# A mixture-of-experts layer with 96 slots per expert, bf16 token lists and a down bias summed per token

### Which function is being tuned?

```python
def _moe(x, router_w, router_b, wgu, bgu, wd, bd):
    ...
    logits = (jnp.einsum('td,ed->te', xt, router_w, preferred_element_type=F32) + router_b.astype(F32))
    top_v, top_e = lax.top_k(logits, TOP_K)          # TOP_K = 4 of 32
    gates = jax.nn.softmax(top_v, axis=-1)
    ...
    def _expert_block(args):
        xb, e = args
        gu = xb @ wgu[e] + bgu[e]                    # 1024 -> 2048
        gate = jnp.minimum(gu[:, :D_EXPERT], SWIGLU_LIMIT)
        up = jnp.clip(gu[:, D_EXPERT:], -SWIGLU_LIMIT, SWIGLU_LIMIT)
        hdn = (up + 1.0) * gate * jax.nn.sigmoid(gate * SWIGLU_ALPHA)
        return hdn @ wd[e] + bd[e]                   # 1024 -> 1024
    ...
    ys = ys * row_gate[:, None].astype(ys.dtype)
    out = jax.ops.segment_sum(ys, row_tok, num_segments=t + 1)[:t]

h = _layer_norm(DEEPNORM_ALPHA * h + y, ln_g[i, 0], ln_b[i, 0])
y = _moe(h, ...)
h = _layer_norm(DEEPNORM_ALPHA * h + y, ln_g[i, 1], ln_b[i, 1])
```

### What was edited?

Each expert gets S = 96 slots instead of 128. The gathered rows, the hidden rows, their turned forms and the PSUM results are 96 wide or high. The token list becomes one bf16 product: the one-hot matrix is bf16, the token number is given as two bf16 values (tile offset and position), the gate as three bf16 parts, and VectorE sums the parts out of PSUM. The down bias leaves the loop: in the prologue the gates are turned, a float32 matmul of gates (512 x 32) by `bd` (32 x 1024) gives each token's bias sum, and VectorE forms the initial rows `ALPHA * h1 + bias sum`, which ScalarE formed as `ALPHA * h1` before. The nine matmuls that ran during the first gather are gone. A further pass follows if an expert has over 96 tokens.

```diff
+S = 96
+MC = 96
-SIZES = range(40, 100, 4)
+SIZES = range(40, S, 4)
-WARM, WARM_AGAIN = 12, 9
+WARM = 12
+PARTS = 3
...
-        hot = sb("hot", [P, NT, P])
-        val = sb("val", [P, NT, 2])
+        hot = sb("hot", [P, NT, S], BF16)
+        val = sb("val", [P, NT, 2 * PARTS], BF16)
...
+        def turn_slots(src):
+            for k in range(KD):
+                last = nc.tensor.transpose(ps_t[:, k // 4, (k % 4) * S:(k % 4 + 1) * S],
+                                           src[:, k * P:(k + 1) * P], ident[0:S, 0:S])
+            return last
...
-                nc.tensor.matmul(ps_gu[:, n, :], xt_high[:, k, :], high[:, s, cols], start=False, stop=False)
-                nc.tensor.matmul(ps_gu[:, n, :], xt_high[:, k, :], low[:, s, cols], start=False, stop=False)
+                nc.tensor.matmul(ps_gu[0:MC, n, :], xt_high[:, k, :], high[:, s, cols], start=False, stop=False)
+                nc.tensor.matmul(ps_gu[0:MC, n, :], xt_high[:, k, :], low[:, s, cols], start=False, stop=False)
...
-        def down_bias(dst=ps_y):
-            for n in range(2):
-                last = nc.tensor.matmul(dst[:, n, :], three16[:], d_bias[:, n * BANK:(n + 1) * BANK],
-                                        start=True, stop=False)
-            return last
...
-            def start_sum(t):
-                nc.scalar.activation(z[:, t, :], h1[:, t, :], ACT.Copy, scale=ALPHA).then_inc(h1_scaled, 1)
...
-                nc.vector.tensor_copy(slot_e, listed).then_inc(gidx_ready, 1)
+                nc.vector.tensor_reduce(slot_e, listed, AX.X, ALU.add).then_inc(gidx_ready, 1)
...
+            def sum_start(t):
+                dve.wait_ge(bias_summed, t + 1)
+                src = (ps_gu[:, 0:2], ps_gu[:, 2:4], ps_y[:], ps_gu[:, 0:2])[t].rearrange("p b n -> p (b n)")
+                nc.vector.scalar_tensor_tensor(out=h1[:, t, :], in0=h1[:, t, :], scalar=ALPHA, in1=src,
+                                               op0=ALU.mult, op1=ALU.add).then_inc(sum_ready, 1)
...
+            low_part(0, (GU, 0))
+            dve.wait_ge(hot_used, 2)
+            nc.vector.tensor_reduce(slot[0:S, 0, 1:2], listed[:, 1:2, :], AX.X, ALU.add).then_inc(gates_ready, 1)
+            dve.wait_ge(h1_stored, 16 * NT)
+            sum_start(0)
+            low_part(0, (GU, 1))
+            sum_start(1)
+            low_part(0, (GU, 2))
+            sum_start(2)
+            sum_start(3)
...
-            pe.wait_ge(db_landed, 16)
-            warm(WARM_AGAIN)
+            for t in range(NT):
+                if t == NT - 1:
+                    pe.wait_ge(sum_ready, 1)
+                dst = (ps_gu[:, 0:2], ps_gu[:, 2:4], ps_y[:], ps_gu[:, 0:2])[t]
+                for n in range(2):
+                    last = nc.tensor.matmul(dst[:, n, :], gate_t[:, t * P:(t + 1) * P],
+                                            down_rows[:, n * BANK:(n + 1) * BANK], start=True, stop=True)
+                last.then_inc(bias_summed, 1)
             pe.wait_ge(xg_landed, 16)
             pe.wait_ge(most_ready, 2)
-            turn(ps_t, xg[:]).then_inc(xg_turned, 1)
+            turn_slots(xg[:]).then_inc(xg_turned, 1)
```

More of the change, by code:

```diff
@@ L89 @@
 C_SLOT = C_ID + P
-C_EXP = C_SLOT + P
+C_EXP = C_SLOT + S
 C_TOK = C_EXP + E
-C_SPARE = C_TOK + NT
+C_SPARE = C_TOK + 2
 C_UP = C_SPARE + 1
@@ L108, in shape_constants @@
     c[:, C_ID:C_ID + P] = np.eye(P)
-    c[:, C_SLOT:C_SLOT + P] = i + 1
+    c[:, C_SLOT:C_SLOT + S] = i[0:S] + 1
     c[:, C_EXP:C_EXP + E] = np.arange(E)
-    c[:, C_TOK:C_TOK + NT] = i[:, None] + P * np.arange(NT) - ABSENT
+    c[:, C_TOK] = i
     c[:, C_SPARE] = SEQ + i
@@ L159, in trunk @@
         place = sb("place", [P, NT, E])
-        value = sb("value", [P, NT, E, 2])
+        gate = sb("gate", [P, NT, E])
+        gate_rest = sb("gate_rest", [P, NT, E])
+        value = sb("value", [P, NT, E, 2, PARTS], BF16)
         tri16 = sb("tri16", [P, P], BF16)
@@ L211, in trunk @@
         low = sb("low", [P, RING, UW], F32R)
[L212 to L221, removed]
+        xt_high = sb("xt_high", [P, KD, MC], F32R)
+        xt_low = sb("xt_low", [P, KD, MC], F32R)
+        ht_high = sb("ht_high", [P, KD, MC], F32R)
+        ht_low = sb("ht_low", [P, KD, MC], F32R)
+        xt = sb("xt", [P, KD, S])
+        ht = sb("ht", [P, KD, S])
+        glu = sb("glu", [S, F])
+        up = sb("up", [S, F])
+        y = sb("y", [S, D])
+        place_x = sb("place_x", [P, NT, NX])
+        over = sb("over", [1, NX])
+        seq_f = sb("seq_f", [1, NX])
+        slot_x = sb("slot_x", [P, 2])
         ident = cst[:, C_ID:C_ID + P]
@@ L257, in trunk @@
         h1_ready = sem("h1_ready")
-        h1_scaled = sem("h1_scaled")
+        down_rows_landed = sem("down_rows_landed")
+        gates_ready = sem("gates_ready")
+        gates_turned = sem("gates_turned")
+        gates_copied = sem("gates_copied")
+        gate_parts = sem("gate_parts")
+        bias_summed = sem("bias_summed")
+        sum_ready = sem("sum_ready")
         h1_stored = sem("h1_stored")
@@ L309, in trunk @@
         x_listed = sem("x_listed")
+        x_slot = sem("x_slot")
         x_gidx = sem("x_gidx")
@@ L348, in turn @@
             return last
+        def turn_slots(src):
[3 more added lines that the diff above has]
+            return last
+        turned_slots = ps_t[:, :, 0:4 * S]
         def gate_up_bias():
             for n in range(4):
-                last = nc.tensor.matmul(ps_gu[:, n, :], three16[:], gu_bias[:, n * BANK:(n + 1) * BANK],
+                last = nc.tensor.matmul(ps_gu[0:MC, n, :], three16[:, 0:MC], gu_bias[:, n * BANK:(n + 1) * BANK],
                                         start=True, stop=False)
@@ L358, in gate_up @@
             for n in range(4):
-                last = nc.tensor.matmul(ps_gu[:, n, :], xt[:, k, :], gu_ring[:, k, n * BANK:(n + 1) * BANK],
+                last = nc.tensor.matmul(ps_gu[0:S, n, :], xt[:, k, :], gu_ring[:, k, n * BANK:(n + 1) * BANK],
                                         start=False, stop=(k == KD - 1))
@@ L381, in down @@
             for n in range(2):
-                last = nc.tensor.matmul(ps_y[:, n, :], ht[:, k, :], wd_ring[:, k, n * BANK:(n + 1) * BANK],
-                                        start=False, stop=(k == KD - 1))
+                last = nc.tensor.matmul(ps_y[0:S, n, :], ht[:, k, :], wd_ring[:, k, n * BANK:(n + 1) * BANK],
+                                        start=(k == 0), stop=(k == KD - 1))
             return last
@@ L390, in down_parts @@
                     at = (k % 2) * D + n * BANK
-                    nc.tensor.matmul(dst[:, n, :], hid_high[:, k, :], high[:, s, at:at + BANK],
-                                     start=False, stop=False)
-                    nc.tensor.matmul(dst[:, n, :], hid_high[:, k, :], low[:, s, at:at + BANK],
+                    nc.tensor.matmul(dst[0:MC, n, :], hid_high[:, k, :], high[:, s, at:at + BANK],
+                                     start=(k == 0), stop=False)
+                    nc.tensor.matmul(dst[0:MC, n, :], hid_high[:, k, :], low[:, s, at:at + BANK],
                                      start=False, stop=False)
@@ L396, in down_parts @@
                     at = (k % 2) * D + n * BANK
-                    last = nc.tensor.matmul(dst[:, n, :], hid_low[:, k, :], high[:, s, at:at + BANK],
+                    last = nc.tensor.matmul(dst[0:MC, n, :], hid_low[:, k, :], high[:, s, at:at + BANK],
                                             start=False, stop=(k == KD - 1))
@@ L526, in _ @@
             largest = sp.value_load(most[0:1, 0:1], min_val=0, max_val=SEQ)
-            with sp.If(largest > P):
+            with sp.If(largest > S):
                 sp.wait_ge(x_tables, 1)
@@ L690, in iteration @@
                         gated().then_inc(glu_ready, 1)
-            act.wait_ge(bias_stored, 32 * NB)
-            act.wait_ge(small_cast, 6)
-            for k in range(RING):
+            act.wait_ge(bias_stored, 16 * NB)
+            act.wait_ge(small_cast, 7)
+            high_part(0, (GU, 0))
+            act.wait_ge(gates_turned, 1)
+            nc.scalar.activation(gate_t[:], ps_gu[0:E, 3, :], ACT.Copy).then_inc(gates_copied, 1)
+            for k in range(1, RING):
                 high_part(0, (GU, k))
-            act.wait_ge(h1_stored, 16 * NT)
+            for t in range(NT - 1):
+                store_sum(t)
             act.wait_ge(ranked, 1)
             act.wait_ge(xg_turned, 1)
[L700 to L704, removed]
+            copy_turned(xt_high[:, :, 0:S], turned_slots).then_inc(xt_high_ready, 1)
+            store_sum(NT - 1)
+            act.dma_start(acc_dram[SEQ:SEQ + P, :], h1[:, 0, :]).then_inc(acc_stored, 16)
             iteration(0)
@@ L721, in _ @@
             act.wait_ge(y_free, E)
-            weigh(slot[:, E - 1, 1:2], ps_gu[:, 0:2, :]).then_inc(y_ready, 1)
+            weigh(slot[0:S, E - 1, 1:2], ps_gu[0:S, 0:2, :]).then_inc(y_ready, 1)
             act.wait_ge(most_ready, 2)
```

(129 more changed lines are left out.)

186 lines of the change are left out of this document (65 added, 121 removed).

### What does the profiler show before the change?

One profiled execution on the slowest core, in us unless ns is written; L12 is line 12 of the kernel. 1 busy time (PEld: TensorE's weight loads), 2 busy tenths in 40 slices (PEclk: granted clock), 3 DMA queues, 4 the chain that ended last, 5 costly groups with the idle time before them and its releaser, 6 DMA issues.

```text
span 1299.1 us, 18211 instructions
## 1 busy us (share of the span) xinstructions
PE 1236.6 (95%) x5791; PEld 1010.9 (78%) x5856; DVE 1100.9 (85%) x806; ACT 883.1 (68%) x547; POOL 165.8 (13%) x108
## 2 busy tenths in 40 slices
PE   9879999999999999999999999999999999999980
PEld 6757888888888888888888888888888888888860
DVE  4748898888888898888888988888888988888865
ACT  3426777777777777777777777777777777777751
POOL 1120001111111001111111011111110011111112
PEclk8779999999999999999999999999999999999995
DMA  9768999999999999999999999999999999999723
GB/s 358 273 224 300 356 355 344 368 374 355 327 346 396 352 341 375 370 352 353 346 353 368 351 362 352 341 363 357 362 374 342 366 358 349 367 364 330 281 75 137
DMA packets 88121, 435.70 MB, mean 335 GB/s; under 512 B 12911, under 2 KB 14959, under 8 KB 55334
## 3 DMA queue, kind: packets, MB, share of 16 engines
q1 hardware_dynamic: 75824, 414.02, 85.1%
q0 software_dynamic: 8928, 17.02, 5.8%
q10 hardware_dynamic: 3350, 4.44, 1.0%
HBM read 419.90 MB, written 16.01 MB: 336 GB/s over the span
## 4 chain that ended last, share of the span: by engine, by line
PE 93%; DMA 3%; DVE 2%; issue 1%; ACT 0%; SPq 0%; POOLq 0%; ACTq 0%
PE ps_gu L367 18%; PE ps_gu L368 18%; PE ps_gu L370 18%; PE ps_y L393 9%; PE ps_y L391 9%; PE ps_y L397 9%; PE ps_t L346 4%; PE ps_t L412 2%; PE ps_gu L352 2%; PE ps_y L376 1%; DMA xin<-in_x 1%; DMA xg<-h_rows,gidx 1%; DMA acc_rows<-y,sidx 1%; PE ps_y L1219 1%; PE ps_gu L1206 1%
## 5 line engine op out<-in xcount | busy, mean ns | idle before, releaser
L972 DVE TENSOR_TENSOR low<-gu_ring,high 128x2048 fp32r<-128x2048 f32 x260 | 592.5, 2289 | 96.4 <-ACT high L575 96.4
L575 ACT ACTIVATE high<-gu_ring 128x2048 fp32r<-128x2048 f32 x260 | 495.7, 1918 | 189.7 <-PE ps_gu L370 164.7
L367 PE MATMUL ps_gu<-high,xt_high 128*128 128x512 f32 x1024 | 412.6, 403 | 1.8 <-DVE xt_low L1068 1.8
L368 PE MATMUL ps_gu<-low,xt_high 128*128 128x512 f32 x1024 | 401.1, 392 | 0.0
L972 DVE TENSOR_TENSOR low<-wd_ring,high 128x2048 fp32r<-128x2048 f32 x124 | 283.9, 2289 | 32.0 <-ACT high L575 32.0
L575 ACT ACTIVATE high<-wd_ring 128x2048 fp32r<-128x2048 f32 x124 | 238.1, 1920 | 83.7 <-PE ps_gu L370 73.0
L370 PE MATMUL ps_gu<-high,xt_low 128*128 128x512 f32 x1024 | 274.9, 391 | 0.0
L367 PEld LDWEIGHTS ps_gu<-high,xt_high 128*128 128x128 f32 x1024 | 193.1, 189 | 44.7 <-DVE xt_low L1068 3.2
L370 PEld LDWEIGHTS ps_gu<-high,xt_low 128*128 128x128 f32 x1024 | 193.0, 188 | 41.0
L368 PEld LDWEIGHTS ps_gu<-low,xt_high 128*128 128x128 f32 x1024 | 193.4, 189 | 38.1
L391 PE MATMUL ps_y<-high,ht_high 128*128 128x512 f32 x496 | 202.0, 407 | 0.0
(11 more groups left out here) (132 smaller groups left out, 684.9 us busy)
## 6 DMA issues: line engine op xcount, KB each, us to landing
gu_ring<-in_moe_wgu SPq DMA_DIRECT2D x256, 1024.0 KB, 7.5
wd_ring<-in_moe_wd SPq DMA_DIRECT2D x124, 1024.0 KB, 7.4
gu_ring<-in_moe_wd SPq DMA_DIRECT2D x4, 1024.0 KB, 7.9
acc_rows<-z ACTq DMA_DIRECT2D x5, 512.0 KB, 8.7
xin<-in_x SPq DMA_DIRECT2D x4, 512.0 KB, 11.0
h_rows<-h SPq DMA_DIRECT2D x4, 512.0 KB, 4.9
xin<-acc_rows SPq DMA_DIRECT2D x4, 512.0 KB, 5.2
out_rows<-h SPq DMA_DIRECT2D x4, 512.0 KB, 2.6
```

The costliest lines, as they stand in the source:

```text
L367: nc.tensor.matmul(ps_gu[:, n, :], xt_high[:, k, :], high[:, s, cols], start=False, stop=False)
L368: nc.tensor.matmul(ps_gu[:, n, :], xt_high[:, k, :], low[:, s, cols], start=False, stop=False)
L575: nc.scalar.activation(high[:, ring_slot(e, unit), :], raw(e, unit), ACT.Copy).then_inc(high_ready, 1)
L972: nc.vector.tensor_tensor(low[:, s, :], raw(e, unit), high[:, s, :].bitcast(F32), ALU.subtract)\
```

### What were the times without the change?

| | |
|---|---|
| median of 3 runs | 1302.59 us (1298.72 to 1307.52) |
| profiled execution | 1301.01 us, of which the span is 1299.1 us |
| TensorE matmul busy | 1236.6 us (95%) |
| VectorE busy | 1100.9 us (85%) |
| ScalarE busy | 883.1 us (68%) |
| GpSimd busy | 165.8 us (13%) |
| DMA | 435.70 MB, 335 GB/s in the mean |
| mean granted clock of TensorE | 0.969 of full speed |
| chain that ended last | 93% TensorE, 3% DMA, 2% VectorE |

### Faster or slower?

The edit saved 2.4% of the run time.

The changed kernel takes 1271.46 us (median of 4 runs, 1269.08 to 1273.66) against 1302.67 us before: a ratio of 0.9758, with a 95% interval from 0.9719 to 0.9798. The profiled execution took 1269.95 us, its span is 1268.1 us.

The account below looks back on a forecast made before the run. TensorE was taken to bound the expert loop: 1.1 to 1.4 us saved per expert, 35 to 43 us over 31 to 32 experts, plus 1 to 2 us at the start. It predicted 1269 us, range 1254 to 1294.

Parts of the forecast that it names:

- 35 to 43 us in the loop: Expert loop: 1.1 to 1.4 us leave TensorE's chain per expert, 35 to 43 us over 31 to 32 experts.
- 1 to 2 us at the start: Start of the first expert: TensorE arrives with its clock up, which saves 1 to 2 us.
- TensorE bounds the loop and what it loses is gained: Expert loop: TensorE sets the time, busy for 36.63 of an expert's 36.77 us, against VectorE's 32.65 and ScalarE's 26.67.
- Down bias 0.45 us: Expert loop: removing the two down-bias matmuls takes 0.45 us per expert off TensorE's chain.
- list 0.55: Token list per expert: about 0.55 of 0.79 us goes, as four bf16 loads take some 0.06 us each.
- turns 0.1 to 0.4: Two turns of eight transposes per expert: 0.1 to 0.4 us saved, because they stream 96 columns.
- A 512-column matmul costs 0.227 us whatever the number of output rows, so the 144 split matmuls keep their time: Expert loop: 96 rows shorten only what streams slots; an expert's 144 split matmuls keep 32.7 us.
- The rival, that the denser loop slows its matmuls by contention: Follow-up with 128 weight columns: matmul step and time stay as with the whole change, 1271 us; no chance given.
- The first expert starts near the old 81.8 us with the clock up, 1 to 2 us saved: Prologue: gather starts over 1 us earlier, but bias matmuls, sums and low parts lie beside it; start near 81.8 us.
- DMA may stop the gain, but mostly gives way: Weight transfers, share already 0.99: packets must become faster when asked for sooner; if not, the time is 1280 to 1300.
- 36.9 us of transfers for an expert: DMA at present packet times: 34.5 us of weights and 2.4 of indirect rows per expert, together about 36.9.
- An expert with over 96 tokens would need a second pass: Strongest way to slower: a serial pass, 34 us of weight loads and as much of float32 matmuls, about 1345 us.

### Why the prediction came out right, and which of its steps missed

The main cause of the measured gain is that work left the chain of TensorE, which bounds the expert loop. An expert went from 36.77 to 35.67 us, and TensorE is busy for all 35.67. With 128 slots kept, so that only the bf16 token list and the down bias moved to the prologue were left of the change, the kernel took 1274.5 us against 1302.7 before; that is 28 of the 31 us. Without any down bias, the old kernel's expert fell by 0.47 us and its time by 12.1 us.

The forecast was 1269 us and the kernel took 1271.5. That this came so close is in part luck. The forecast's own terms, 35 to 43 us in the loop and 1 to 2 us at the start, taken off 1302.6 us give 1258 to 1267; the 2 us and more above that had no term of their own. What was gained in the loop, from the end of the first expert's gate-and-up units to the last result, was 33.0 us, and the start lost time.

- *TensorE bounds the loop and what it loses is gained.* Right. From the second expert on, before, after and in the experiments, no wait for a low part is over 0.3 us.
- *Down bias 0.45 us, list 0.55, turns 0.1 to 0.4 for an expert.* The down bias was right (0.47 measured). The list gave more than forecast, 0.72 us, from 0.94 to 0.22 (its four bf16 matmuls cost 0.055 us each). The turns gave 0.44 us, as eight transposes with 96 instead of 128 streamed columns went from 0.87 to 0.66 us.
- *A 512-column matmul costs 0.227 us whatever the number of output rows, so the 144 split matmuls keep their time.* This step failed. With 96 columns of weights the split matmul, which multiplies high and low parts, steps 0.230 to 0.231 us: a weight unit of twelve matmuls went from 2.72 to 2.77 us, and an expert lost 0.60 of the 1.70 us that the other terms had saved. The forecast sum was 1.1 to 1.4 us for an expert, and 1.10 measured lies at its lower end only because the other terms saved more than forecast and so hid part of this loss. Two runs show the width to be the cause. With 128 columns of weights and all else of the change kept, the kernel took 1261.4 us, 10.1 less than the change, with units of 2.72 us; the old kernel with nothing but the width cut to 96 became 11.6 us slower (1314.3), with units of 2.76. The rival, that the denser loop slows its matmuls by contention, falls with the first of the two: that loop is the densest of all. With 64 columns a unit takes 2.76 us too, so in these runs the extra step is the price of not being 128 wide. The step rises although the load itself gets shorter (188, 161 and 135 ns for 128, 96 and 64 columns) and is shorter than the step, so the load's length is not what is paid for; what is, stays open.
- The Trainium skill ("TensorE: Matmul & The Clock Gate", section "Weight-path perf modes — Fast Weight Load (FWL) and DoubleRow") says that the fast load is on when there are 128 weight columns and the type is not FP32. By that rule both narrower widths lose it. The bf16 loads agree: 109 ns for 64 columns, 122 for 96, but 98 for 128. The loads of the split (fp32r) operands grow evenly, by 27 ns for every 32 columns up to 128, and show no such jump; whether the slower matmul step comes from the same mode, no run here shows.
- *The first expert starts near the old 81.8 us with the clock up, 1 to 2 us saved.* This step failed too. The first split matmul started at 85.07 us. The eight float32 matmuls of gates by down bias lie in the chain for 13.9 us, at 0.43 us a record, at a granted clock of 0.50, which is the lower of the two levels, 1.2 GHz. The clock was not up when the split matmuls began either: they step 0.43 us at first, and 0.23 from 87.5 us on, where 1.00 was granted. From the first one-hot matrix to the first split matmul 21.9 us pass instead of 18.7. With these matmuls left out it was 15.5; of the difference about 4 us are theirs and 2.4 come from shorter VectorE sums, by an estimate. The clock did come back sooner, after 2 us of split matmuls instead of 5. That left a loss of 2.1 us where a gain of 1 to 2 was forecast.
- *DMA may stop the gain, but mostly gives way.* Right. The forecast's 36.9 us of transfers for an expert was somewhat high, as it counts all 414 MB of the queue as weights in the loop, of which they are 403; the share of 0.98 over 25 experts of 36.77 us is 36.0. The loop got them in 35.67, and in 35.29 with the wide matmuls, at 369 and 372 GB/s instead of 358. The share (0.98 before, 0.99 and 1.00 after) hardly moved.
- *An expert with over 96 tokens would need a second pass.* It did not happen: there is no further pass in the trace after. (The 1345 us given for it is more than its two terms of 34 us on top of 1269 make, 1337.)

### What carries over to other kernels?

Fewer live rows need not mean a narrower matmul. Shrink what streams the rows (transposes, copies, one-hot matrices), and try to keep the stationary operand 128 wide, with zeros in the unused columns: here that gave 1261.4 instead of 1271.5 us. Where one engine bounds a loop, count every small matmul between the large ones: six bias matmuls, a list and two turns were 4.1 of 36.8 us. And work that leaves a loop for a prologue runs at the prologue's clock and on the prologue's chain: here some 4 us of start, by an estimate, for matmuls whose counterparts had cost about 12 us in the loop.

### What did the runs show of the hardware?

- A split matmul of 512 columns in a steady stream steps 0.227 us with 128 columns of weights and 0.230 with 96 or 64, at the full granted clock (units of twelve in 2.72 and 2.76 us; 2.77 in the changed kernel).
- A bf16 weight load takes 98 ns with 128 columns, 122 with 96, 109 with 64; an fp32r one 188, 161, 135.
- A DMA share of 0.98 was no limit: over 25 experts the same queues carried 358 GB/s at 0.98 in the old loop, 369 at 0.99 in the new and 372 at 1.00 in the densest, and the loop did not wait for them.
- Eight float32 transposes in a row take 0.87 us with 128 slots and 0.66 with 96, at the full granted clock.
- With 64 columns of weights the stretch around six bf16 bias matmuls took 1.82 us against 1.34 with 96, with gaps of 0.41 us in the weight loads where the type changes, for which there is no explanation.
